# Attention steps run in pairs, with the tails' attention among the first of them and the down projections cut in halves among the up projections

## The chip, the cores and the metric

The kernel runs on the 8 cores of one Trainium2 chip. Cores 0 to 3 are one die, 4 to 7 the other. Each core gets half of the positions of one of the four batch rows and runs the same program on its own data; the cores never talk to each other. The metric is the device time of one execution in microseconds, that of the slowest core. A core has five engines with a program each: TensorE (matmuls and transposes, results in PSUM), VectorE, ScalarE, GpSimd (called POOL in the profile) and SyncE (SP), which here issues nearly all DMAs. They meet through semaphores alone.

## The reference

One layer of an encoder on x (4, 8192, 1024). Half of the mixing is a gated MLP on blocks of 128 positions (A), the other half attention with a forget bias (B):

```python
h = rms_norm(x, norm_mix_g); z = h @ w_in           # 1024 -> 2568 columns
out_a = spatial_gating(gelu(z[:, :512]), gelu(z[:, 512:1024]), ...)
# q, k, v: 8 heads of 64; c = cumsum(log_sigmoid(f_logit))
s = q @ k.T / 8 + c[t] - c[s], where s <= t;  out_b = softmax(s) @ v
x = x + concat(out_a, out_b) @ w_out
a = causal_depthwise_conv(rms_norm(x, norm_ffn_g) @ w_up, width=3) + b_conv
x = x + (silu(a[:, :2816]) * a[:, 2816:]) @ w_down   # d_ff = 2816
out = rms_norm(x, norm_final_g)
```

## The kernel before

A core owns 8 segments of 512 positions and computes keys and values for 16 (its own and those of the core that has the other half). The program has three parts.

*The front* (to line 1353) norms x, multiplies by w_in, does the gated MLP and writes keys, values, queries, the gated MLP's output and bf16 copies of w_out, w_up and w_down to DRAM.

*The tails.* The convolution of a segment needs the two positions before it, which the core doesn't own. For these 2 x 8 positions (NT = 16 in one tile) the attention is computed first, by itself: for each of the four pairs of heads hp, `h_scores(hp)` multiplies 64 blocks of keys by 16 queries for the two heads e in turn (line 1369, after a mask matmul, line 1363), VectorE adds the bias (line 996), ScalarE takes the exponential (line 704), and `h_values(hp)` multiplies by the values (line 1380). Keys and values of a pair of heads come in loads of 2 MB each (`load_h`, lines 471 and 472) into two buffers. Results are transposed (line 1391) and copied (line 706), and only then does TensorE start the steps.

*The steps.* The attention is swept in 1152 steps: segment i has 4 pairs of heads with 8i + 8 blocks of 128 keys, one block a step. In step s TensorE multiplies one block of keys by the 512 queries for both heads (line 1408, two matmuls with 64 rows each, in the two halves of the array's rows; at the last four blocks also a mask, line 1413), ScalarE takes the exponential of both (line 800), and TensorE multiplies by the values, eight matmuls of 65 columns (line 1428). Values are scaled ahead in chunks of four steps, one half by VectorE (line 1033), one by POOL (line 1196). After the last block of a pair of heads VectorE normalises (lines 1046 to 1051).

Between the steps TensorE does the linear work of earlier segments, unit by unit, in the order of a list that class Plan builds. A unit has an entry in the list and uses one of two PSUM banks in turn; the next but one has to wait till it is emptied (semaphore s_le). Units are: OT (transposes of the attention's output), WO (output projection, 8 matmuls of 512 columns, line 1469; WH the same for the tails), T (transposes of the normed rows, line 1478), TH and AT (the tails' up projection, 16 small matmuls, line 1497), UP (up projection, 8 matmuls, line 1511) and DN (down projection, 22 matmuls, line 1521). For an UP unit ScalarE copies PSUM to AG (line 776), VectorE does the three taps of the convolution (lines 1132, 1136, 1139), ScalarE a tanh (line 790), and VectorE the gate (lines 1086, 1089) into ACTT, one of 22 column tiles; chunk j here means UP units (j, 0) and (j, 1) with the gate. POOL copies the two halo columns (line 1214). For WO and DN units VectorE adds PSUM to x (line 1080). ScalarE's squares (lines 719, 727) and a chain of small VectorE operations (lines 822 to 827) give the norms' factors, and lines 1065 and 1075 apply them. For AT units VectorE masks the result into AHALO (lines 1120, 1122).

The list is spread evenly: one unit of cost is one matmul of 512 columns, `target(s)` says how many units must be done after step s, beginning at step 36, such that everything ahead of the transposes OT of segment 7 is done with the last step. The engines that empty banks are told by `fin`, the step in which a unit is complete, and do it so many steps later, in a fixed order between their own step work. What follows, from OT of segment 7 on (its WO, DN of segment 6, T, UP and DN of segment 7), runs after the steps.

## Time and profile before

| | us |
|---|---|
| median of three runs | 2989.5 (2988.5 to 3093.9) |
| the profiled execution | 2985.8 |
| its spans, the eight cores | 2971.7 to 2984.2 |
| TensorE busy | 2501.7 (84%) |
| VectorE busy | 1948.0 (65%) |
| ScalarE busy | 1806.0 (61%) |
| POOL busy | 539.9 (18%) |

The profile is of the slowest core (core 6). A span is the time from its first to its last instruction. Busy times are sums over the whole span; PE is TensorE, PEld its loading of weights, DVE VectorE, ACT ScalarE. Matmuls are pipelined and their ends are modelled, so the time between two starts says more than a duration. The granted clock is 1.00 at 2.4 GHz and 0.50 at 1.2 GHz.

### The profile page before, as it was taken

What the parts mean: (1) busy time and instruction counts of PE and PEld (TensorE: products, weight loads), DVE (VectorE), ACT (ScalarE), POOL (GpSimd) and SP (SyncE); (2) the same over time, 40 slices, a digit from 0 to 9 for tenths busy, and PEclk for the clock granted to TensorE, in tenths of its full rate; (3) what the DMA queues carried; (4) which work ended last, traced back from release to release, by engine and by line L of the source; (5) the groups of instructions that cost most, each with busy time, mean ns of one, the idle gap of its engine ahead of it and who ended that gap; (6) DMA issues with size and microseconds to landing.
All of it is one profiled execution on the core that took longest, in us unless ns stands there. A gap on an engine that the chain in (4) does not pass through costs nothing.

```text
span 2984.2 us, 66441 instructions; the slowest of 8 cores (2971.7 to 2984.2 us)
## 1 busy us (share of the span) xinstructions
PE 2501.7 (84%) x21326; PEld 1130.8 (38%) x21326; DVE 1948.0 (65%) x3449; ACT 1806.0 (61%) x2347; POOL 539.9 (18%) x650
## 2 busy tenths in 40 slices
PE   3788888864887789889898988998899989888867
PEld 1344444433443334334333433343334334333323
DVE  4666667742367744993698379638954993697584
ACT  3455555421676667777777777677777777775221
POOL 1000000000222222322232223222322232231010
PEclk8899999975889999999999999999999999999999
DMA  9776666527433231532253234314332532342220
GB/s 276 214 216 207 207 210 205 183 92 265 146 89 117 80 98 52 178 102 88 81 165 95 75 119 144 105 46 139 130 99 68 162 112 72 107 139 89 64 92 29
DMA packets 233837, 384.93 MB, mean 129 GB/s; under 512 B 18704, under 2 KB 181008, under 8 KB 230304
## 3 DMA queue, kind: packets, MB, share of 16 engines
q1 hardware_dynamic: 233216, 380.10, 40.7%
q8 instruction: 185, 3.03, 0.4%
q14 instruction: 148, 1.21, 0.1%
q10 hardware_dynamic: 288, 0.59, 0.1%
HBM read 319.15 MB, written 61.47 MB: 128 GB/s over the span
## 4 chain that ended last, share of the span: by engine, by line
PE 40%; DVE 33%; issue 15%; ACT 6%; SPq 3%; DMA 2%; DVEq 2%; ACTq 0%; POOL 0%; PEldq 0%; POOLq 0%
PE PS L1521 10%; DVE Y L1136 8%; DVE Y L1132 8%; PE PS L1428 6%; PE PS L1408 6%; PE PS L1469 4%; PE PS L1257 4%; DVE Y L1086 4%; PE PS L1511 3%; PE PS L1252 3%; DVE VP L1033 2%; ACT AG L776 2%; DVE ACTT L1089 1%; ACT PT L800 1%; DVE X L1075 1%
## 5 line engine op out<-in xcount | busy, mean ns | idle before, releaser
L800 ACT ACTIVATE PT<-PS 128x1024 bf16<-128x1024 f32 (+3 forms) x1152 | 1112.3, 995 | 310.6 <-PE PS L1408 257.8
L1511 PE MATMUL PS<-HT,WR 128*128 128x512 bf16 x2816 | 773.8, 394 | 158.1 <-ACT AG L776 111.5
L1196 POOL TENSOR_TENSOR VP<-VR,WG 128x520 bf16<-128x520 bf16 x288 | 381.2, 1324 | 1286.1 <-ACT WG L713 679.6
L1408 PE MATMUL PS<-QR,KR 64*128 64x512 bf16 (+2 forms) x2304 | 453.3, 389 | 50.8 <-ACT PT L800 49.3
L1428 PE MATMUL PS<-VP,PT 128*128 128x65 bf16 x8832 | 486.1, 198 | 10.8 <-DVE OB L1051 10.3
L1428 PEld LDWEIGHTS PS<-VP,PT 128*128 128x128 bf16 x8832 | 352.6, 99 | 257.6 <-issue 255.3
L776 ACT COPY AG<-PS 128x512 f32<-128x512 f32 x352 | 206.8, 593 | 343.9 <-DVE Y L1086 326.9
L1511 PEld LDWEIGHTS PS<-HT,WR 128*128 128x128 bf16 x2816 | 233.9, 100 | 380.1 <-issue 237.3
L1521 PE MATMUL PS<-WD,ACTT 128*128 128x512 bf16 x1408 | 353.0, 380 | 3.4 <-DVE ACTT L1089 3.3
L1214 POOL COPY AG<-AHALO 128x2 f32<-128x2 f32 x352 | 155.6, 457 | 1042.6 <-DVE Y L1086 748.6
L1033 DVE TENSOR_TENSOR VP<-VR,WG 128x520 bf16<-128x520 bf16 x288 | 206.5, 717 | 182.7 <-PE PS L1428 169.7
L1132 DVE TENSOR_SCALAR Y<-AG,WC,BC 128x512 f32<-128x512 f32 x352 | 283.8, 806 | 54.0 <-ACT AG L776 45.4
L1408 PEld LDWEIGHTS PS<-QR,KR 64*128 64x128 bf16 x2304 | 114.2, 93 | 518.1 <-issue 512.8
L1136 DVE SCALAR_TENSOR_TENSOR Y<-AG,WC,Y 128x512 f32<-128x512 f32 x352 | 276.9, 787 | 38.1 <-DVE Y L1132 1.8
L1139 DVE SCALAR_TENSOR_TENSOR Y<-AG,WC,Y 128x512 f32<-128x512 f32 x352 | 269.7, 766 | 37.5 <-DVE Y L1136 0.9
L1252 PE MATMUL PS<-WIN,HTA 128*128 128x512 bf16 (+1 forms) x1600 | 272.6, 323 | 13.1 <-ACT HTA L611 13.1
L1080 DVE TENSOR_TENSOR X<-X,PS 128x512 f32<-128x512 f32 (+1 forms) x130 | 89.2, 686 | 295.8 <-PE PS L1521 186.8
L1257 PE MATMUL PS<-HTA,WIN 128*128 128x512 bf16 x768 | 186.8, 400 | 36.3 <-DVE VSTG L924 34.9
L1252 PEld LDWEIGHTS PS<-WIN,HTA 128*128 128x128 bf16 x1600 | 123.3, 100 | 145.9 <-issue 33.7
L1521 PEld LDWEIGHTS PS<-WD,ACTT 128*128 128x128 bf16 x1408 | 118.6, 97 | 105.8 <-issue 8.1
L1469 PE MATMUL PS<-WR,OUTT 128*128 128x512 bf16 x512 | 141.1, 400 | 17.6 <-ACT OUTT L744 17.0
L1089 DVE TENSOR_TENSOR ACTT<-Y 128x512 bf16<-128x512 f32 x176 | 121.8, 692 | 19.1 <-DVE Y L1086 0.9
(160 smaller groups left out, 1882.1 us busy)
## 6 DMA issues: line engine op xcount, KB each, us to landing
WR<-wusc SPq DMA_DIRECT2D x176, 512.0 KB, 3.9
VR<-vsc SPq DMA_DIRECT2D x288, 130.0 KB, 2.5
KR<-ksc SPq DMA_DIRECT2D x288, 128.0 KB, 2.2
XA<-x SPq DMA_DIRECT2D x15, 2048.0 KB, 13.6
WST<-w_up SPq DMA_DIRECT2D x44, 512.0 KB, 6.1
WR<-wosc SPq DMA_DIRECT2D x16, 1024.0 KB, 5.3
X<-x SPq DMA_DIRECT2D x8, 2048.0 KB, 8.7
out<-X SPq DMA_DIRECT2D x32, 512.0 KB, 5.0
```

Of the source, the lines that this page charges most:

```text
L776: a.copy(out=AG[u % 4][:, 2:514], in_=bank(b)).then_inc(e, 1)
L800: a.activation(out=PT[s % NPT][:, :, d * 128:512], in_=sc[:, :, d * 128:512], func=AF.Exp).then_inc(s_exp, 1)
L1132: v.tensor_scalar(out=Y[u % 4][:, :], in0=AG[u % 4][:, 2:514], scalar1=WC[:, cj, 2:3], scalar2=BC[:, cj:cj + 1], op0=ALU.mult, op1=ALU.add ...
L1136: v.scalar_tensor_tensor(out=Y[u % 4][:, :], in0=AG[u % 4][:, 1:513], scalar=WC[:, cj, 1:2], in1=Y[u % 4][:, :], op0=ALU.mult, op1=ALU.add ...
L1139: v.scalar_tensor_tensor(out=Y[u % 4][:, :], in0=AG[u % 4][:, 0:512], scalar=WC[:, cj, 0:1], in1=Y[u % 4][:, :], op0=ALU.mult, op1=ALU.add ...
L1196: p.tensor_tensor(out=VP[1][n % NPR][:, :].rearrange("p (b c) -> p b c", b=8), in0=VR[n % NVR][:, :].rearrange("p (b c) -> p b c", b=8), i ...
L1252: i = pe.matmul(b[:, 0:w], lhsT=ht[:, k, t * 128:(t + 1) * 128], rhs=WIN[:, k, c0:c0 + w], start=(k == 0), stop=(k == 7))
L1257: i = pe.matmul(b, lhsT=WIN[:, k, c0:c0 + 128], rhs=ht[:, k, :], start=(k == 0), stop=(k == 7))
L1408: r = pe.matmul(PSUM[:, o + d * 128:o + 512], lhsT=KR[n % NKR][kr, (kb % 4) * 128:(kb % 4 + 1) * 128], rhs=QR[m % NQR][kr, d * 128:512], s ...
L1428: r = pe.matmul(PSUM[:, o:o + 65], lhsT=PT[s % NPT][:, e, q * 128:(q + 1) * 128], rhs=VP[q // 2][n % NPR][:, (kb % 4) * VW + 65 * e:(kb % ...
L1511: r = pe.matmul(b, lhsT=WR[:, q % 4, k * 256 + y * 128:k * 256 + (y + 1) * 128], rhs=HT[:, k, :], start=(k == 0), stop=(k == 7))
L1521: r = pe.matmul(b, lhsT=ACTT[:, k, x * 128:(x + 1) * 128], rhs=WD[:, k, y * 512:(y + 1) * 512], start=(k == 0), stop=(k == NCH - 1))
```

## The change

- **Steps in pairs.** TensorE issues the scores of steps s + 2 and s + 3 together, then values and linear work of s, then those of s + 1. It waits for ScalarE once a pair, for both exponentials. Values follow one step closer (PV_LAG 1 for 2). ScalarE empties banks only after the second exponential of a pair.
- **The tails' attention among the steps.** It is cut into 16 units (pair of heads, half of the keys, head). Unit u has its scores in step 8 + 4u, VectorE's addition at 9 + 4u, the exponential at 10 + 4u and the values at 11 + 4u, in banks 6 and 7, which the linear work doesn't need before step 78. The loads are halved; w_down is loaded at step 76.
- **The plan.** A down projection is cut by its rows: DA takes the first 11 of the 22 tiles, DB the other 11, each with its own addition to x. DA units of a segment stand among its own last up projections, DB units among the first of the next one's. The output projection of the next segment and the transposes T stand among the last chunks too. DN of segment 6 comes ahead of OT of segment 7, so among the steps. The linear work begins at step 78.
- **Norms.** The normed rows have a buffer of their own (HBT); the norm of a segment is worked out during the last chunks of the one before, the final norm in two halves during chunks 5 to 10 of the next.
- **Buffers.** Key and value chunks have 3 buffers (before 4), exponentials 5 (before 6); values are scaled 7 steps ahead (before 5).

```diff
+H_FIRST, H_EVERY, H_UNITS = 8, 4, 16
+H_END = H_FIRST + H_EVERY * H_UNITS + 6
...
+KA = 11
+DB_AT = (1, 2, 3, 4, 5, 6, 7, 8)
+DA_AT = (12, 15, 17, 18, 19, 20)
+OT_AT = 12
+WO_AT = (13, 13, 14, 14, 15, 16, 16, 17)
...
                 c += [(("UP", i, j, a), 8) for a in range(2)]
-            if i + 1 < NS:
+                if 0 < i < NS - 1 and j in DB_AT:
+                    d = DB_AT.index(j)
+                    c.append((("DB", i - 1, d // 2, d % 2), NCH - KA))
+                if j in DA_AT:
+                    d = DA_AT.index(j)
+                    c.append((("DA", i, d // 2, d % 2), KA))
+                if i + 2 < NS:
+                    if j == OT_AT:
+                        c += [(("OT", i + 1, n, 0), 2.2) for n in range(2)]
+                    c += [(("WO", i + 1, d // 4, d % 4), 8) for d in range(8) if WO_AT[d] == j]
+            if i + 2 < NS:
+                c += [(("T", i + 1, t, 0), 2.2) for t in range(2)]
+                c.append((("DA", i, 3, 0), KA))
+                c += [(("T", i + 1, t, 0), 2.2) for t in range(2, 4)]
+                c.append((("DA", i, 3, 1), KA))
...
-    plan = Plan(st, st.last[3] + 5, ("OT", NS - 1, 0, 0))
+    plan = Plan(st, H_END, ("OT", NS - 1, 0, 0))
...
-    NPT, NKR, NVR, NPR, NQR = 6, 4, 4, 3, 3
-    PV_LAG = 2
-    V_AHEAD, WGE_AHEAD, WGD_AHEAD = 5, 8, 11
+    NPT, NKR, NVR, NPR, NQR = 5, 3, 3, 3, 3
+    PV_LAG = 1
+    V_AHEAD, WGE_AHEAD, WGD_AHEAD = 7, 10, 13
...
+                    if u == H_UNITS - 1:
+                        sp.wait_ge(s_obh, 4)
+                        sp.wait_ge(s_oht, 1)
+                        sp.dma_start(out=WD[:].rearrange("p c n -> p (c n)"), in_=wdsc).then_inc(s_wd, 16)
...
+            def tails_exp(u):
+                a.wait_ge(s_sh, u + 1)
+                if u >= 2:
+                    a.wait_ge(s_hpv, u - 1)
+                a.activation(out=PH[u % 2][:, :], in_=SH[u % 2][:, :], func=AF.Exp).then_inc(s_ph, 1)
...
-                upto = plan.done_by(s - 1, lin)
+                upto = plan.done_by(s - 2, lin) if s % 2 else lin
...
+            def h_scores(u):
+                hp, z, e = u // 4, u // 2 % 2, u % 2
...
+                for kb in range(32):
+                    r = pe.matmul(bank(6)[:, kb * NT:(kb + 1) * NT], lhsT=KH[y % 2][kr, kb * 128:(kb + 1) * 128], rhs=QH[kr, hp, :],
+                                  start=False, stop=True, skip_group_check=True)
                 r.then_inc(s_hqk, 1)
...
-                if s >= 2:
-                    pe.wait_ge(s_exp, s - 1)
+                if s >= 2 and s % 2 == 0:
+                    pe.wait_ge(s_exp, s)
...
             scores(0)
-            for s in range(NST + PV_LAG):
-                if s + 1 < NST:
-                    scores(s + 1)
...
+            scores(1)
+            for s in range(0, NST, 2):
+                if s + 2 < NST:
+                    scores(s + 2)
+                    scores(s + 3)
+                if st.steps[s][2] == 0:
+                    run_linear(s)
+                    run_linear(s + 1)
+                    values(s)
+                    values(s + 1)
                 else:
-                    if z >= 0:
-                        values(z)
+                    values(s)
                     run_linear(s)
+                    values(s + 1)
+                    run_linear(s + 1)
```

The instructions of TensorE, in the first segment's steps, before (scores are QR,KR, masks CM,ident, values VP,PT; lines as before the change):

```order
L1428 MATMUL PS<-VP_1,PT 128x65 x6
L1408 MATMUL PS<-QR,KR 128x512 x2
L1428 MATMUL PS<-VP_1,PT 128x65 x4
L1408 MATMUL PS<-QR,KR 128x512 x2
L1428 MATMUL PS<-VP_1,PT 128x65 x2
L1408 MATMUL PS<-QR,KR 128x512 x2
```

And there in the changed kernel, whose lines are others (L1492 scores, L1512 values, L1444 the tails' mask, L1447 their scores, L1460 their values):

```order
L1492 MATMUL PS<-QR,KR 128x512 x4
L1444 MATMUL PS<-MASKH,ident 128x512
L1447 MATMUL PS<-QH,KH 128x16 x32
L1512 MATMUL PS<-VP_1,PT 128x65 x16
L1492 MATMUL PS<-QR,KR 128x512 x2
L1497 MATMUL PS<-CM,ident 128x128 x2
L1492 MATMUL PS<-QR,KR 128x384 x2
L1497 MATMUL PS<-CM,ident 128x128 x2
L1512 MATMUL PS<-VP_1,PT 128x65 x16
L1460 MATMUL PS<-VH,PH 16x65 x32
```

A unit's scores now stand behind the first pair's and its values two steps later; four score matmuls are together where two were.

TensorE in mid program, in an up projection (HT,WR), before:

```order
L1408 MATMUL PS<-QR,KR 128x512 x2
L1428 MATMUL PS<-VP_2,PT 128x65 x8
L1511 MATMUL PS<-HT,WR 128x512 x4
L1408 MATMUL PS<-QR,KR 128x512 x2
L1428 MATMUL PS<-VP_2,PT 128x65 x8
L1511 MATMUL PS<-HT,WR 128x512 x4
```

And after (L1597 up projection, L1608 down projection, WD,ACTT):

```order
L1492 MATMUL PS<-QR,KR 128x512 x4
L1512 MATMUL PS<-VP_0,PT 128x65 x8
L1597 MATMUL PS<-HT,WR 128x512 x3
L1608 MATMUL PS<-WD,ACTT 128x512
L1512 MATMUL PS<-VP_0,PT 128x65 x8
L1608 MATMUL PS<-WD,ACTT 128x512 x4
L1492 MATMUL PS<-QR,KR 128x512 x4
L1512 MATMUL PS<-VP_0,PT 128x65 x8
L1608 MATMUL PS<-WD,ACTT 128x512 x4
L1512 MATMUL PS<-VP_0,PT 128x65 x8
L1608 MATMUL PS<-WD,ACTT 128x512 x2
L1597 MATMUL PS<-HT,WR 128x512 x2
```

Eleven down matmuls now part one chunk of up projection from the next, and the scores come once for two steps.

ScalarE at a segment border, before (L800 exponentials, L757 copies of the transposes T, L727 a square, L713 the weights' exponential):

```order
L800 ACTIVATE PT<-PS 128x1024 x7
L757 COPY HT<-PS 128x8x128
L727 ACTIVATE AG,ST<-X 128x1024
L757 COPY HT<-PS 128x8x128
L800 ACTIVATE PT<-PS 128x1024
L713 ACTIVATE WG<-WG 128x2x96
L757 COPY HT<-PS 128x8x128
```

And after (L858 exponentials, L809 those copies, L824 and L848 copy and tanh of an up projection):

```order
L824 COPY AG<-PS 128x512
L848 ACTIVATE AG<-Y 128x512
L858 ACTIVATE PT<-PS 128x1024 x2
L809 COPY HT<-PS 128x8x128 x2
L858 ACTIVATE PT<-PS 128x1024 x2
L809 COPY HT<-PS 128x8x128
L858 ACTIVATE PT<-PS 128x1024 x2
L809 COPY HT<-PS 128x8x128
L858 ACTIVATE PT<-PS 128x1024 x4
```

The copies stand behind whole pairs of exponentials.

## Rows read from the trace of the kernel before

**Rows 1.** Stretches of the span: busy us by engine, granted clock, DMA share, GB/s.
```profile
659.00:693.00 34.00, 11.88 (x347) 8.98 (x348) 9.54 (x9) 2.11 (x2) 0.00 (x0) 0.50 0.94 304
794.00:2728.00 1934.00, 1725.21 (x15711) 739.47 (x15709) 1325.58 (x2079) 1386.97 (x1750) 494.89 (x583) 0.96 0.34 106
```

**Rows 2.** Same view, columns PE, PEld, DVE, ACT, POOL: four stages.
```profile
849.00:1076.00 227.00, 179.81 (x1777) 81.49 (x1776) 166.47 (x287) 140.63 (x182) 49.89 (x71) 0.91 0.32 98
...
1184.00:1352.00 168.00, 146.22 (x1302) 61.43 (x1302) 152.05 (x219) 122.06 (x166) 50.80 (x68) 0.98 0.44 137
1352.00:1460.00 108.00, 103.77 (x958) 44.97 (x959) 39.66 (x83) 78.71 (x92) 22.95 (x16) 0.98 0.22 65
...
2795.00:2937.00 142.00, 98.25 (x381) 38.82 (x381) 122.82 (x189) 37.57 (x69) 17.45 (x44) 0.89 0.25 82
```

**Rows 3.** Waits from 1184 to 1352: who for whom, us, times, longest.
```profile
ACT AG L776 <- DVE Y L1086: 37.9, 20, 4.1
...
PE PS L1511 <- ACT AG L776: 10.6, 11, 2.8
```

**Rows 4.** Timeline of TensorE in a down projection: start, us, instruction.
```profile
1687.40 0.39 PE L1408 MATMUL PS<-QR,KR 64*128 64x512 bf16 x2
1687.72 0.42 PE L1428 MATMUL PS<-VP,PT 128*128 128x65 bf16 x8
1687.98 1.02 PE L1521 MATMUL PS<-WD,ACTT 128*128 128x512 bf16 x4
...
1703.70 0.39 PE L1408 MATMUL PS<-QR,KR 64*128 64x512 bf16 x2
```

**Rows 5.** The chain that ended last: start, us, what.
```profile
2737.36 16.16 PE PS L1469 x64
2753.52 37.99 PE PS L1521 x176
...
2937.15 33.63 PE PS L1521 x155
```

**Rows 6.** Timeline of TensorE, the first scores.
```profile
752.00 1.04 PE L1408 MATMUL PS<-QR,KR 64*128 64x512 bf16 x4 [0.67 <-ACT OUTTH L706]
753.87 0.61 PE L1408 MATMUL PS<-QR,KR 64*128 64x512 bf16 x2 [0.84 <-ACT PT L800]
```

**Rows 7.** The chain, two chunks of the last up projection.
```profile
2834.86 0.76 DVE Y L1136
2840.79 0.76 DVE Y L1136
```

**Rows 8.** Timeline of ScalarE: a copy, exponentials, idle time before them.
```profile
1562.08 0.59 ACT L776 COPY AG<-PS 128x512 f32<-128x512 f32 x1 [2.05 <-DVE Y L1086]
...
1562.56 1.95 ACT L800 ACTIVATE PT<-PS 128x1024 bf16<-128x1024 f32 x2
...
1704.24 1.02 ACT L800 ACTIVATE PT<-PS 128x1024 bf16<-128x1024 f32 x1 [0.52 <-PE PS L1408]
```

**Rows 9.** Groups of one line (ns: least, median, most); a root chain's first and last.
```profile
L719 ACT ACTIVATE AG<-X x32: 1047/1048/1066, 822.9 to 2765.6; 128x1024 bf16<-128x1024 f32 x32
L719 ACT ACTIVATION_READ_ACCUMULATOR AG<-X x32: 185/192/210, 823.8 to 2766.6; 128x1 f32 x32
...
L1080 DVE TENSOR_TENSOR X<-X,PS x130: 676/687/689, 803.1 to 2970.9; 128x512 f32<-128x512 f32 x128, 16x512 f32<-16x512 f32 x2
...
1729.36 0.17 DVE L1071 TENSOR_SCALAR ST<-ST 128x4 f32<-128x4 f32 x1 [1.18 <-ACT AG L727]
...
1732.34 0.16 DVE L827 SCALAR_TENSOR_TENSOR ST<-ST 128x4 f32<-128x4 f32 x1
```

**Rows 10.** Waits from 849 to 1076, same columns.
```profile
PE PS L1511 <- DVE AHALO L1122: 34.7, 20, 4.5
```

**Rows 11.** The tails: timeline of TensorE, and the group of line 1369.
```profile
668.79 1.87 PE L1363 MATMUL PS<-MASKH,ident 128*128 128x512 bf16 x4 [10.94 <-DMA KH<-ksc]
670.59 1.88 PE L1369 MATMUL PS<-QH,KH 64*128 64x16 bf16 x128
...
735.33 1.86 PE L1363 MATMUL PS<-MASKH,ident 128*128 128x512 bf16 x4 [9.62 <-DMA KH<-ksc]
...
L1369 PE MATMUL PS<-QH,KH x512: 171/171/193, 670.6 to 738.8; 64*128 64x16 bf16 x171
```

380 lines of the change are left out of this document (211 added, 169 removed).

## Prediction

> **What bounds the kernel now.** I read the times of all cores first: the spans lie between 2971.7 and 2984.2 us, so one core's trace stands for all; the slowest is read here, in an execution of 2985.8 us. Then I cut the span into stretches [rows 1]. The front ends near 659. From there to 752 the tails' attention runs alone, with TensorE at half clock much of the time. From 794, where the first linear unit starts, to 2728, where the attention steps end, are 1934 us; the last segment's work takes what is left, 256. So the program is A (659 to 794), B (794 to 2728) and C (the rest), and I sum each by itself.
>
> In B, TensorE is 89% busy, ScalarE 72%, VectorE 69% [rows 1]. No engine is full on average, but the average hides a switch that [rows 2] shows: while up projections run (1184 to 1352) VectorE is busy 152 of 168 us; while output and down projections run (1352 to 1460) it is busy 40 of 108 and TensorE 104 of 108. So up projections are paced by VectorE and down projections by TensorE. The waits say how it reaches TensorE [rows 3]: ScalarE's copy of a finished up projection waits for VectorE's gate (37.9 us in the stretch), the copy stands in ScalarE's queue ahead of the exponentials, and TensorE waits for the copy (10.6 us, and for late exponentials besides). The same two stretches then follow each other to the end of B.
>
> What would TensorE need if nothing held it? [Rows 4] is a stretch of down projections in which it never waits: from 1687.40 to 1703.70 are 11 steps and 41 linear matmuls. One linear matmul is 0.216 us (176 in 37.99 us [rows 5]). So a step's attention costs (16.30 - 41 x 0.216) / 11 = 0.68 us, of which 0.32 lies between the start of the scores and that of the values, 0.26 is values, and the rest, 0.09, stands between the last linear matmul and the next scores.
>
> **The change, stage B.** The order puts the scores of two steps side by side. At 752.00 four score matmuls take 1.04 us where two take 0.61 [rows 6]: the second pair costs 0.43, its bare streaming at the half clock that is granted there, and nothing for getting in and out. At full clock bare streaming is 0.21 against the 0.32 + 0.09 paid now, so a pair of steps saves 0.41 - 0.21 = 0.20 us. I take 0.19; the bounds are 0 and 0.20. The Trainium skill (TensorEngine Tiling, Key Properties) says that a change of tiling mode drains TensorE, which is the mechanism these rows suggest, and by it each pair of steps loses one way in and one way out.
>
> The linear work now starts at step 78 (36 before) and must also hold the down projection of segment 6, so it runs at 4.01 units a step (3.71 before), over 1074 steps, 537 pairs. A pair needs 2 x 0.68 - 0.19 + 8.03 x 0.216 = 2.90 us, together 1557 us. The granted clock is 0.96 over B and 0.98 in both stretches of segment 2 [rows 1, 2]; with 0.975 that is 1597 us. Diagonal steps have a mask matmul more and fewer values, which I let cancel.
>
> Can the others follow? VectorE: 1326 us in B, plus 64 additions more of 0.686 [rows 9] (each down projection's two halves are added apart) = 44, plus one more of the chains of small operations that give the inverse root in each segment (3.1 us each [rows 9], at half width little less), some 15, is 1385 us, 87% of 1597. The highest share it held before was 152 of 168, 90%, so it just fits, if the work is even. It nearly is: a chunk of up projection takes VectorE 5.93 us [rows 7] and was followed at once by the next, 16 units or 4.3 steps; now most chunks have 11 or 8 units of other matmuls behind them (6.7 steps, some 10 us). Not so the chunks 0, 9 to 11 and 21, and the root chains and norms lie on chunks 5 to 10 and 18 to 20: I count 7 us of waiting a segment. ScalarE: 1387 less 40 exponentials of about 1 us that move ahead of B is 1349 us, 84%. But its order is stiffer: two exponentials take 1.95 us [rows 8], start 0.54 after the scores (1703.70 to 1704.24 [rows 4, 8]), and the next pair of scores waits for both. So about 0.4 us of a pair of 2.9 is slack, and copies and gates must fit between: a copy (0.59) with a hyperbolic tangent of like length mostly does, a square (1.05 + 0.19 [rows 9]) behind a copy does not. With 22 tangents and 8 squares a segment I take 10 us. At a border four transposes of 2.2 units each share two banks with a down projection's unit, each waiting for a copy of 1 us: 6 us, and 2 us for the attention's two transposes. Together 25 us a segment (bounds 8, the borders alone, and see the rivals), over 6 segments of steps 236 to 1152: 150 us.
>
> Segment 0 is another matter. Each chunk begins with a halo unit that VectorE must empty, in its order, before TensorE may go on: 34.7 us of waits [rows 10] in 227 us for 22 chunks, 10.3 us a chunk, with VectorE only 73% busy [rows 2]. For chunks 0 to 11 nothing is put in between, so 10.3 stays where the pace would be 18 units, 4.5 steps, 6.6 us: 12 x 3.7 = 44 us. B = 1597 + 150 + 44 = 1791 us, 143 less than before.
>
> **Stage A.** The tails' loads of 2 MB held TensorE four times, for 10.94 us at first and 9.62 at last [rows 11]; that stretch of 93 us goes. The chunks for the first steps are now loaded first, so scores start about 664. Steps 0 to 7 run at ScalarE's pace, 0.54 + 1.95 = 2.5 us a pair: 10 us. Behind the first nine loads 8.9 MB are queued (two units' halves 4.2, weights 2.1, x 2.1, the rest 0.5) and the fourth key chunk stands behind them; at the 304 GB/s of 659 to 693 [rows 1] it lands near 692, needed near 683: 8 us. Then 16 units of the tails, one in four steps. In the pair that holds a unit, TensorE does scores (0.5 to 1.0), values (0.3), the mask and 32 small matmuls (about 1.3), VectorE the addition (0.7, as a 512 wide one [rows 9]), ScalarE the unit's exponential ahead of the pair's second one: 0.6 + 1.0. Nothing overlaps: 4.4 to 5.4 us. The other pair takes 2.5 to 2.9. I take 7.6 for four steps, 122 us in all. Six more steps, 8 us. Then WD (5632 KB, 19 us at the same 304 GB/s) goes out at step 76, and SP, which waits for the tails' transposes, holds the key and value loads behind it; rings are 3 deep now and cover 6 steps of 1.4 us: 10 us. A ends at 664 + 10 + 8 + 122 + 8 + 10 = 822, 28 later than before. Bounds: 797, if units hide in ScalarE's shadow and no load is late, and 850.
>
> A rule speaks against the new order inside a unit. The rows: with the two heads' small matmuls in turn, 128 take 1.88 us, 15 ns each; now 32 of one head follow each other in one half of the rows. The value matmuls, all with the same rows, take 32 ns each (eight in 0.26 us [rows 4]), so I took 32 x 0.03 = 1 us. A single load and matmul, without any overlap, would be 171 ns [rows 11], 5.5 us a unit. That upper end is a rival below. It is what the Trainium skill (TensorE: Matmul & The Clock Gate, The mechanism) would have: weight loads overlap matmuls in flight only for other row groups.
>
> **Stage C.** From the last scores (2727.1) to the output projection (2737.36) 10 us and that projection's 16.16 stay [rows 5]. The down projection of segment 6 (37.99 us [rows 5]) is gone; with it goes the cover of the norm: addition 0.7, square 1.2, root chain 3.1 [rows 9], four multiplications 5, a transpose and its copy 1.5, together 12 us in the open. The up projections took 142 us at VectorE's pace [rows 2], of which 2 were the wait for the last gate; the six halves' additions mixed in add 4: 144. Of the last down projection only 88 matmuls stand at the end, 19 us for 33.63 [rows 5], then 14 as before. 10 + 16 + 12 + 144 + 19 + 14 = 215 us, against 257 from 2727.1 to 2984.2.
>
> The sum: 822 + 1791 + 215 = 2828 us of span, and 1.6 around it: **2830 us**. The profiled execution took 2985.8 and the median is 2989.5, so the two may be compared directly: 5.3% less.
>
> **The rivals.**
> *All stalls vanish.* A at 797, B with the segment's 25 us down to the 8 of its borders (1597 + 44 + 48 = 1689), C 212: 2700 us. For it: TensorE stayed full in [rows 4]. Against it: there VectorE had two thirds free. Chance 0.20.
> *ScalarE paces the pairs.* If copies that wait for a gate push each pair to 3.4 us, B is 537 x 3.4 + 44 + 48 = 1918, the time 2957: within 2%. For it: such a wait is 2.05 us long in one row, right ahead of two exponentials [rows 8]. Chance 0.14.
> *The same mechanism, fully open, ends slower.* If nothing of ScalarE's linear work hides, a pair is 2.5 + 0.79 (average work) + 0.6 (a wait of 2 us a chunk) = 3.9 us, B 2186, the time 3225. It decides at 3.46 us a pair for no gain and 3.57 for a loss of 2%. Against it: in the up stretch of [rows 2] 352 matmuls at 3.71 a step took 168 us, 3.5 for two steps, with that wait in every chunk of 16 units; now most chunks are longer. Chance 0.06.
> *The tails' matmuls go one by one.* 4.3 us more a unit, 69 in all: 2899. Chance 0.07.
> *Nothing is evened out.* Steps keep the 1934 / 1114 = 1.736 us of before: B 1864, the time 2903. Against it: the two kinds of stretches have different limits in [rows 2]. Chance 0.05.
> The forecast keeps 0.48, with 2780 to 2890 as its own range.
>
> **How the numbers follow.** About 2% is what a measurement of this kernel can tell from no change; it lies at 2930 and 3049. Below 2930 are nearly all of the forecast, the first rival, most of the two at 2900 and a little of the 2957: 0.80. Within 2%: 0.15. Slower: 0.05. For 8 in 10 I leave out half of the fast rival, below 2710, and the slow one with a third of the 2957, above 2955. The lower bound of the pairs' saving, none, would add 537 x 0.19 = 102 us, 2932, and the bounds of stage A 25 less or 28 more; all of that lies inside.
>
> **What would show it.** The step of 78 (first attention transposes) near 822; from there to the last scores about 1790 us; four score matmuls in a row starting every 2.9 to 3.1 us, with 0.53 to the values; VectorE's busy share nearly even, near 77%; 10 us a chunk in the first segment's early chunks; after the steps 215 us, without a run of 176 down matmuls. Wrong would be: exponentials that start over 0.6 us after the scores in most pairs, long waits of TensorE for ScalarE, a stretch of tails under 90 or over 150 us, key chunks that are waited for in mid program.

## The result, and the profile after

The changed kernel takes 3027.9 us (median of 4 executions) where the kernel before, run beside it, takes 2993.1: the ratio is 1.012, 95% interval 1.0084 to 1.0157. It is 1.2% slower, within the 2%, where I forecast 2830 us and 5.3% faster. One execution of each kernel ran far longer (3093.9 and 3145.0 us; in the latter one die was granted a clock of 0.79 for 0.91), and ratios leave such slow executions out. The profiled execution took 3024.1 us. The three stages of the prediction, here for the slowest core (columns: busy us of TensorE, its weight loads, VectorE, ScalarE, GpSimd, with counts; granted clock; DMA share; GB/s; these answer to [rows 1]):

```profile
span 3022.6 us, 65975 instructions; the slowest of 8 cores (3006.9 to 3022.6 us)
665.00:850.00 185.00, 115.76 (x1806) 80.52 (x1823) 52.26 (x112) 80.34 (x104) 25.23 (x19) 0.65 0.45 152
850.00:2806.00 1956.00, 1627.70 (x15163) 756.41 (x15430) 1357.62 (x2200) 1329.54 (x1710) 477.15 (x579) 0.94 0.33 106
2806.00:3022.00 216.00, 149.64 (x671) 65.36 (x682) 158.89 (x278) 54.24 (x94) 16.62 (x40) 0.91 0.22 74
```

| stage | predicted | measured |
|---|---|---|
| first scores | 664 | 665.3 |
| A ends (first attention transposes) | 822 | 849.6 |
| B (to the last scores) | 1791 | 1956.2 |
| C (rest of the span) | 215 | 216.8 |

C and the start are right; A ends 28 us late and B is 165 us longer than forecast. In B this trace lacks some 270 records of matmuls; a run with the same work there (e12 below) has them all and shows TensorE busy for 1660 us, so about 296 us of B are waits, against 209 of 1934 before [rows 1]. Who waits for whom in B (us in all, times, longest; the lines of VectorE and ScalarE are among them because TensorE's go back to them):

```profile
...
DVE Y L1194 <- ACT AG L824: 300.3, 155, 8.9
...
PE PS L1597 <- DVE X L1140: 95.4, 56, 6.6
ACT AG L824 <- DVE Y L1146: 71.9, 29, 7.0
...
PE PS L1512 <- DVE OB L1113: 42.1, 12, 13.1
PE PS L1597 <- ACT AG L824: 39.7, 16, 6.2
...
PE PS L1492 <- ACT PT L858: 30.6, 52, 2.6
PE PS L1597 <- DMA WR<-wusc: 21.2, 5, 5.3
...
PE PS L1539 <- DVE X L1140: 18.6, 6, 4.8
```

Three kinds of hold come of VectorE: up projections wait 95 us for a bank that an addition (L1140) must empty, values wait 42 for the division of the last head pair (L1113), and up projections wait 40 for copies of ScalarE, which themselves wait for VectorE's gate (L1146). Of the rest, scores wait 31 us for exponentials, up projections 21 for weights and the attention transposes (L1539) 19 for additions. Where nothing of this strikes, the pairs run as forecast; here the scores start 2.87 us apart, 0.54 ahead of the values (start, length, instruction on TensorE):

```profile
2014.42 0.60 PE L1492 MATMUL PS<-QR,KR 64*128 64x512 bf16 x4
2014.96 0.42 PE L1512 MATMUL PS<-VP,PT 128*128 128x65 bf16 x8
...
2017.29 0.60 PE L1492 MATMUL PS<-QR,KR 64*128 64x512 bf16 x4
...
2020.15 0.60 PE L1492 MATMUL PS<-QR,KR 64*128 64x512 bf16 x4
```

And this is a hold, in chunks 9 to 12 of a segment. VectorE has a root chain for the final norm (twelve small operations in 3.8 us, of which the first and the last are shown) and two final multiplications (L1135) among the taps:

```profile
1575.66 0.16 DVE L1131 TENSOR_SCALAR ST<-ST 128x2 f32<-128x2 f32 x1
...
1579.34 0.16 DVE L891 SCALAR_TENSOR_TENSOR ST<-ST 128x2 f32<-128x2 f32 x1
...
1582.61 1.28 DVE L1135 SCALAR_TENSOR_TENSOR X<-X,ST,GF 128x1024 f32<-128x1024 f32 x1
...
1587.38 1.28 DVE L1135 SCALAR_TENSOR_TENSOR X<-X,ST,GF 128x1024 f32<-128x1024 f32 x1
...
1600.75 0.54 DVE L1194 TENSOR_SCALAR Y<-AG,WC,BC 128x512 f32<-128x512 f32 x1
...
1602.91 0.68 DVE L1146 SCALAR_TENSOR_TENSOR Y<-AG,Y 128x512 f32<-128x512 f32 x1
1603.70 0.69 DVE L1149 TENSOR_TENSOR ACTT<-Y 128x512 bf16<-128x512 f32 x1
1604.92 0.68 DVE L1140 TENSOR_TENSOR X<-X,PS 128x512 f32<-128x512 f32 x1
```

ScalarE's copy waits for the late gate, TensorE for the copy, and later TensorE's second attention transposes for the addition, which stands behind taps and gate though its matmuls were over at 1600.4:

```profile
1586.75 0.59 ACT L824 COPY AG<-PS 128x512 f32<-128x512 f32 x1 [6.45 <-DVE Y L1146]
```

```profile
1587.76 1.44 PE L1597 MATMUL PS<-HT,WR 128*128 128x512 bf16 x3 [6.20 <-ACT AG L824]
...
1599.57 0.81 PE L1608 MATMUL PS<-WD,ACTT 128*128 128x512 bf16 x3
...
1605.86 0.68 PE L1539 MATMUL PS<-ident,OB 128*128 128x128 bf16 x7 [4.79 <-DVE X L1140]
```

### The profile page after: what moved, and what is told of

The parts are those of the page before. It is cut to its first block, busy times and chain, and to the rows that moved or that the text cites. A ratio compares the mean times of both kernels' runs of the same rounds, so it can differ in the third digit from the quotient of the medians.

```text
span 3022.6 us, 65975 instructions; the slowest of 8 cores (3006.9 to 3022.6 us)
## 1 busy us (share of the span) xinstructions
PE 2407.7 (80%) x20972; PEld 1162.7 (38%) x21326; DVE 1996.1 (66%) x3633; ACT 1785.7 (59%) x2355; POOL 534.0 (18%) x650
## 4 chain that ended last, share of the span: by engine, by line
PE 41%; DVE 27%; issue 16%; ACT 7%; DMA 4%; SPq 2%; DVEq 2%; ACTq 0%; another core or an unknown queue 0%; POOL 0%; PEldq 0%; POOLq 0%
PE PS L1597 11%; PE PS L1492 7%; PE PS L1512 6%; PE PS L1608 5%; DVE Y L1198 5%; PE PS L1338 4%; DVE Y L1194 4%; ACT PT L858 4%; DVE Y L1146 3%; DMA VR<-vsc 3%; PE PS L1555 2%; PE PS L1333 2%; DVE X L1140 2%; ACT AG L824 1%; DVE VP L1095 1%
## 5 line engine op out<-in xcount | busy, mean ns | idle before, releaser
L858 ACT ACTIVATE PT<-PS 128x1024 bf16<-128x1024 f32 (+3 forms) x1152 | 1080.6, 989 | 558.5 <-PE PS L1492 480.4
L1597 PE MATMUL PS<-HT,WR 128*128 128x512 bf16 x2646 | 738.1, 398 | 218.5 <-DVE X L1140 106.1
L1512 PEld LDWEIGHTS PS<-VP,PT 128*128 128x128 bf16 x8832 | 397.9, 101 | 414.8 <-issue 306.1
L1512 PE MATMUL PS<-VP,PT 128*128 128x65 bf16 x8832 | 482.3, 199 | 68.2 <-DVE OB L1113 60.2
L1492 PE MATMUL PS<-QR,KR 64*128 64x512 bf16 (+2 forms) x2304 | 376.4, 397 | 89.2 <-ACT PT L858 77.7
L1194 DVE TENSOR_SCALAR Y<-AG,WC,BC 128x512 f32<-128x512 f32 x352 | 215.8, 613 | 310.2 <-ACT AG L824 305.5
L1597 PEld LDWEIGHTS PS<-HT,WR 128*128 128x128 bf16 x2816 | 241.8, 101 | 443.6 <-issue 285.5
L1608 PE MATMUL PS<-WD,ACTT 128*128 128x512 bf16 x1324 | 352.9, 385 | 25.5 <-ACT HT L809 9.0
L1095 DVE TENSOR_TENSOR VP<-VR,WG 128x520 bf16<-128x520 bf16 x288 | 232.1, 806 | 177.0 <-DMA VR<-vsc 107.0
L824 ACT COPY AG<-PS 128x512 f32<-128x512 f32 x352 | 207.2, 593 | 210.9 <-DVE Y L1146 141.9
L1492 PEld LDWEIGHTS PS<-QR,KR 64*128 64x128 bf16 x2304 | 75.0, 95 | 324.4 <-issue 315.2
L1140 DVE TENSOR_TENSOR X<-X,PS 128x512 f32<-128x512 f32 (+1 forms) x194 | 131.0, 681 | 103.6 <-PE PS L1608 66.8
L1608 PEld LDWEIGHTS PS<-WD,ACTT 128*128 128x128 bf16 x1408 | 120.0, 98 | 130.4 <-issue 41.3
L1149 DVE TENSOR_TENSOR ACTT<-Y 128x512 bf16<-128x512 f32 x176 | 132.1, 751 | 19.9 <-DVE Y L1146 1.9
L1555 PE MATMUL PS<-WR,OUTT 128*128 128x512 bf16 x484 | 128.2, 386 | 5.6 <-ACT OUTT L796 3.9
```

What stands on the lines that cost most here:

```text
L858: a.activation(out=PT[s % NPT][:, :, d * 128:512], in_=sc[:, :, d * 128:512], func=AF.Exp).then_inc(s_exp, 1)
L1095: v.tensor_tensor(out=VP[0][n % NPR][:, :].rearrange("p (b c) -> p b c", b=8), in0=VR[n % NVR][:, :].rearrange("p (b c) -> p b c", b=8), i ...
L1194: v.tensor_scalar(out=Y[u % 4][:, :], in0=AG[u % 4][:, 2:514], scalar1=WC[:, cj, 2:3], scalar2=BC[:, cj:cj + 1], op0=ALU.mult, op1=ALU.add ...
L1492: r = pe.matmul(PSUM[:, o + d * 128:o + 512], lhsT=KR[n % NKR][kr, (kb % 4) * 128:(kb % 4 + 1) * 128], rhs=QR[m % NQR][kr, d * 128:512], s ...
L1512: r = pe.matmul(PSUM[:, o:o + 65], lhsT=PT[s % NPT][:, e, q * 128:(q + 1) * 128], rhs=VP[q // 2][n % NPR][:, (kb % 4) * VW + 65 * e:(kb % ...
L1597: r = pe.matmul(b, lhsT=WR[:, q % 4, k * 256 + y * 128:k * 256 + (y + 1) * 128], rhs=HT[:, k, :], start=(k == 0), stop=(k == 7))
```

## The experiments

Theory 1 lays the loss on the pairs (ScalarE copies late, and its order leaves no room), theory 2 on the plan (half down projections put additions behind taps in VectorE's queue, among other things). Ratios are to the kernel before with their 95% intervals. All stages are of the profiled executions, from the first scores to the first attention transposes of linear work (A), to the last scores (B), to the end (C); "rest" is B less TensorE's busy time. The busy time holds the granted clock too, which in B was 0.93 to 0.96 from run to run. The lag is how many steps back the values are (PV_LAG), 1 where none is given but 2 in the kernel before.

| run | A | B | TensorE busy in B | rest | C | ratio |
|---|---|---|---|---|---|---|
| before | 42* | 1934 | 1725 | 209 | 257 | 1 |
| e3 pairs on the kernel before | 54* | 1905 | 1632 | 273 | 259 | 0.9961 |
| after | 184 | 1956 | 1660 (e12) | 296 | 217 | 1.012 |
| e2b single steps, lookahead 5, lag 2 | 135 | 1976 | 1741 | 235 | 218 | 1.0048 |
| e9 pairs, lookahead 5 | 180 | 1958 | 1659 | 299 | 218 | 1.0102 |
| e10 e13 + ScalarE's two edits | 161 | 1919 | 1652 | 267 | 219 | 0.993 |
| e11 e13 in single steps, lookahead 5, lag 2 | 132 | 1902 | 1724 | 178 | 217 | 0.9764 |
| e12 single steps in A alone | 152 | 1965 | 1660 | 305 | 218 | 1.004 |
| e13 additions, loads, division | 174 | 1878 | 1639 | 239 | 217 | 0.9793 |
| e14 e13 + single steps in A | 149 | 1870 | 1630 | 240 | 216 | 0.9696 |
| e15 e14 + earlier projection | 147 | 1850 | 1623 | 227 | 216 | 0.9622 |
| e16 e15 + covered chunks | 148 | 1848 | 1629 | 220 | 220 | 0.9659 |
| e17 e16 in single steps | 141 | 1906 | 1725 | 181 | 218 | 0.9823 |

(* steps 0 to 35 without the tails, which ran ahead of step 0.)

**Pairs alone, on the kernel before (e3).**

```diff
-            for s in range(NST + PV_LAG):
-                if s + 1 < NST:
-                    scores(s + 1)
...
+            for s in range(0, NST, 2):
+                if s + 2 < NST:
+                    scores(s + 2)
+                    scores(s + 3)
...
-                upto = plan.done_by(s - 1, lin)
+                upto = plan.done_by(s - 2, lin) if s % 2 else lin
```

> The kernel before with the steps in pairs alone (loop of TensorE, the wait of the scores, ScalarE's copies after every second step, normalisation one step after the last values); its plan, its tails and its rings as they were. Pairs free of cost: 2990 minus 105 = 2885 us. Theory 1: in up projections, which VectorE and ScalarE already pace, late copies take the saving back, in down projections it stays (half of the steps): about 2940, within 2960 if the copies cost more. Theory 2: 2885 to 2900, since the old plan has no addition behind taps.

Measured: 0.9961 (0.9941 to 0.998), 2972 us where the kernel before took 2985: an eighth of the 105 us that the pairs were to bring. The timelines of the two kernels show which stretches kept it. First the kernel before: from the first up projection of a segment to its first down projection, and on to the next segment's first up projection (rows of the kernel before that were not shown ahead):

```profile
1180.41 1.01 PE L1511 MATMUL PS<-HT,WR 128*128 128x512 bf16 x2 [1.32 <-ACT HT L757]
...
1378.81 0.38 PE L1521 MATMUL PS<-WD,ACTT 128*128 128x512 bf16 x1
...
1456.93 0.38 PE L1511 MATMUL PS<-HT,WR 128*128 128x512 bf16 x1 [2.03 <-ACT HT L757]
```

And e3, where L1511 and L1521 are the same lines:

```profile
1176.69 1.01 PE L1511 MATMUL PS<-HT,WR 128*128 128x512 bf16 x2 [1.25 <-ACT HT L757]
...
1375.92 0.38 PE L1521 MATMUL PS<-WD,ACTT 128*128 128x512 bf16 x1
...
1388.26 0.61 PE L1408 MATMUL PS<-QR,KR 64*128 64x512 bf16 x4
...
1402.14 0.60 PE L1408 MATMUL PS<-QR,KR 64*128 64x512 bf16 x4
...
1451.44 0.59 PE L1511 MATMUL PS<-HT,WR 128*128 128x512 bf16 x1 [2.94 <-ACT HT L757]
```

The up stretch took 198.4 us before and 199.2 in pairs; the down stretch 78.1 and 75.5. From 1388.26 to 1402.14 are five pairs, 2.78 us each with 37 down matmuls in all: (13.88 - 37 x 0.216) / 10 = 0.59 us of attention a step for 0.68 [rows 4, 5], a pair saves 0.18. So the price is right, TensorE's work in B falls by 93 us (1725 to 1632), and 64 of it are turned into waits: over B, scores wait 92 us for exponentials instead of 43, and up projections 82 for ScalarE's copies instead of 73. In the up stretch VectorE is busy for 165 of 199 us before and 164 of 200 in pairs, and ScalarE's copies wait 38 us for its gates in both; the pairs leave that pace as it was. And the first 36 steps, where ScalarE sets the pace, became 12 us longer (42 to 54).

**Single steps in the new plan (e2, e2b), and the lookahead alone (e9).** e2 puts TensorE's loop, its waits and ScalarE's copies back to single steps.

> The changed kernel with its plan, its tails and its buffers, but with the steps one at a time as before: scores of the next step, values of the step two back, linear work; each score waits for the exponential of the step before last; ScalarE copies after every step what was due one step ago. Prices the pairs inside the new plan. If a pair saves 0.19 us (102 us in stage B) and costs nothing else: 3130 us. Theory 1 (the pairs' late copies cost about what they save): 3028 within 20. Theory 2 (stalls come from the plan, not from the pairs): 3110 to 3140, with TensorE's waits for VectorE's additions still near 95 us.

Measured: 3309 us, 1.0988. This was a flaw of the experiment: with values two steps back and value chunks prepared 7 steps ahead, a ring of three has no room, and VectorE waits 508 us for TensorE in its multiplications of value chunks (from 850 to 2700):

```profile
DVE VP L1095 <- PE PS L1512: 507.6, 159, 12.5
```

It says nothing on the pairs. e2b has the old lookahead with it (`V_AHEAD, WGE_AHEAD, WGD_AHEAD = 5, 8, 11`), e9 that line alone.

> As e2_singles (the changed kernel's plan, tails and rings, steps one at a time as before), and with it the lookahead of the value chunks, 5 steps as before instead of 7. In e2_singles VectorE waited 508 us in its multiplications of value chunks for TensorE, since 7 steps ahead with values two steps back leaves its ring of three no room; this takes that flaw of the experiment out. A pair's saving alone (84 us of TensorE's work in e3_pairs_before): about 3110 us. Theory 1 (pairs cost the new plan about what they save): 3028 within 20. Theory 2 (the waits come from the plan): 3100 to 3130, with TensorE's waits for VectorE's additions near or above 95 us.

> The changed kernel with the lookahead of value chunks and weights of the kernel before (5, 8 and 11 steps instead of 7, 10 and 13), pairs kept. It is the second edit in the run of single steps that took 3006 us, and separates it from the first. If single steps by themselves were what made that run 20 us faster than the changed kernel: within 8 us of 3026 here. If the lookahead did it: near 3005.

Measured: e2b 1.0048 (1.0032 to 1.0064), e9 1.0102 (1.0085 to 1.0119). The lookahead is worth little; single steps make the changed kernel about 0.5% faster. Between e2b and e9 the stages part it: in B the pairs gain 18 us (TensorE's work falls by 82, waits grow by 64), in A they lose 45 (135 against 180). The two differ in more than the pairs: e2b takes the values two steps back, e9 one. And the plan with its halves has, without any pairs, 235 us of waits in B, more than the 209 of the plan before. So both theories hold a part, and "evening out" gave TensorE nothing as long as the additions stood where they did.

**ScalarE's side: copies after every step (e1), the split wait (e4), both (e5).**

```diff
-                upto = plan.done_by(s - 2, lin) if s % 2 else lin
+                upto = plan.done_by(s - 2, lin)
...
-                if s >= 2 and s % 2 == 0:
-                    pe.wait_ge(s_exp, s)
+                if s >= 2:
+                    pe.wait_ge(s_exp, s - 1)
```

> The changed kernel, but ScalarE takes up the copies of finished linear units after every step (units due two steps ago) instead of after every second step only. Theory 1 (late emptying: copies and tangents come once a pair, up to three steps after their matmuls, so that VectorE's additions and TensorE's banks come late): the mean delay of a copy falls by half a step, 0.7 us, for 22 chunks in 7 segments; stage B loses 30 to 60 of its 290 us of TensorE waits: 2970 to 3000 us against 3028. Theory 2 (the plan: a half down projection's addition stands in VectorE's queue behind the taps and the gate of the chunk before, whenever ScalarE copies): within 10 us of 3028.

> The changed kernel, but each score of a pair waits for the exponential that read its own banks (the first for that of two steps ago, the second likewise) instead of the first waiting for both. TensorE can do the first scores of the next pair while ScalarE is still in the second exponential, so ScalarE no longer idles 0.54 us in each pair. If ScalarE's room in a pair is what delays copies (theory 1): 30 to 60 us less, 2970 to 3000. If ScalarE's gap does not matter (theory 2): 3015 to 3028, only part of the 31 us that scores wait for exponentials comes back.

> The changed kernel with both edits of ScalarE's side: copies after every step, and each score of a pair waiting only for the exponential of its own banks. With copies after every step alone, TensorE's waits for additions fell (95 to about 50 us) but its scores waited 132 us for exponentials instead of 31; the split wait should give the second exponential room behind a copy. Theory 1: 20 to 50 us less than 3025, so 2975 to 3005. Theory 2 (what is gained at one wait is lost at the next, since VectorE's queue sets the pace): 3010 to 3028.

Measured: e1 1.0132 (1.0114 to 1.0151), e4 1.0113 (1.009 to 1.0136), no change; e5 1.003 (0.9992 to 1.0069), about 1% less than the changed kernel. In e1 the wait only moved: in B, up projections wait 50 us for additions instead of 95, and scores 138 us for exponentials instead of 31.

```profile
PE PS L1492 <- ACT PT L858: 137.8, 174, 5.6
PE PS L1597 <- DVE X L1140: 50.2, 40, 4.3
```

So copies do come late in pairs, but in pairs ScalarE has no place for them: what is put between the two exponentials holds the next four score matmuls.

**Additions ahead of the taps (e6).** Where a half down projection or an output projection follows a chunk's second up projection, VectorE adds it first:

```diff
+                    if add_first(lin):
+                        if plan.fin[lin + 1] > s - 1:
+                            break
+                        linear(lin + 1)
+                        linear(lin)
+                        lin += 2
```

> The changed kernel, but VectorE takes the addition of the unit that follows a chunk's second up projection (a half down projection or an output projection) ahead of that up projection's taps and gate instead of behind them. Theory 2 (the addition stands in VectorE's queue behind 2.2 us of taps, 1.4 us of gate and their wait for ScalarE's copy, and TensorE's unit after next needs its bank): TensorE's 95 us of up projections waiting for additions and 19 us of attention transposes waiting for them fall below 40; some comes back as waits for gates, and the time is 2950 to 2990 us. Theory 1 (ScalarE's late copies): the wait moves to the copies, 3010 to 3028.

Measured: a span of 2965.8 for 3022.6 us, B 1894 for 1956; two executions took 2962 and 2967 us (too few for an interval). It is the largest step of all, as theory 2 expected. The waits (up projections are now L1616, scores L1511, values L1531):

```profile
PE PS L1511 <- ACT PT L858: 59.9, 70, 2.6
PE PS L1616 <- ACT AG L824: 41.7, 17, 6.2
...
PE PS L1616 <- DVE X L1140: 29.2, 21, 3.4
```

The wait for additions fell from 95 to 29 us, the one for exponentials rose from 31 to 60. No work was taken away; the addition of 0.69 us only stands elsewhere in its queue.

**The loads (e7) and the division (e8).** e7 loads the output projection's inputs and weights at step 22 and x at step 30, and the down projection's weights in 11 pieces; e8 puts the division ahead of the linear units.

```diff
+                if s >= 78 and s % 6 == 0 and (s - 78) // 6 < 11:
+                    z = (s - 78) // 6
+                    sp.dma_start(out=WD[:, 2 * z:2 * z + 2, :].rearrange("p c n -> p (c n)"), in_=wdsc[:, 2048 * z:2048 * z + 2048]).then_inc(s_wd, 16)
```

> The changed kernel with its loads in another order: the output projection's weights and inputs are loaded at step 22 and x at step 30 instead of ahead of step 0, and the down projection's weights go in 11 pieces, one in six steps from step 78, instead of in one load of 5.8 MB at step 76. Expected if the two holes of stage A (17 us before 698.5, and about 15 us of late value chunks behind the large load near 853 to 869) are queueing behind these loads: 25 to 32 us less, 2997 to 3003. If the bytes, not their order, are what is waited for: within 10 us of 3028.

> The changed kernel, but VectorE divides a finished head pair's outputs ahead of the linear units due in that step, as in the kernel before, instead of behind them. TensorE's values wait 29 to 42 us for it after step 78 in the changed kernel and 7 us before. If the place in VectorE's queue is the cause: 15 to 30 us less, 2998 to 3012, with that wait below 15 us. If the wait only moves to the additions that now stand behind it: within 8 us of 3026.

Measured: e7 1.0052 (1.0032 to 1.0071), e8 1.0082 (1.0061 to 1.0102). e8 takes the wait for the division from 42 to 19 us, and the one for additions rises from 95 to 104. e7 takes 16 us from A and 8 from B, e8 13 from B. The two holes that e7 fills, in the changed kernel (VectorE's value chunk and TensorE behind it; then the values behind WD's load, in a stretch with 329 GB/s):

```profile
696.41 0.70 DVE L1095 TENSOR_TENSOR VP<-VR,WG 128x520 bf16<-128x520 bf16 x1 [29.30 <-DMA VR<-vsc]
```

```profile
698.50 1.04 PE L1512 MATMUL PS<-VP,PT 128*128 128x65 bf16 x16 [17.29 <-DVE OB L1113]
...
869.65 1.04 PE L1512 MATMUL PS<-VP,PT 128*128 128x65 bf16 x16 [13.06 <-DVE OB L1113]
```

The view names the division (L1113), but the one ahead of it on VectorE is the multiplication of a value chunk that waited 29.30 us for its load: the key and value chunks of the next steps were queued behind 9 MB.

**Single steps in stage A alone (e12).** In place of the pair loop, steps 0 to 77 take `scores(s + 1)`, `values(s - 1)` and the tails and linear work of s; pairs begin at 78.

> The changed kernel with its first 78 steps (those with the tails' units) one at a time: scores of the next step, values of the step before, tails and linear work; in pairs from step 78 on. Stage A, from the first scores to the first attention transposes, took 184 us in pairs and 135 in the run of single steps at 3006 us. If the pairs make it so (a unit's exponential and addition stand between two exponentials for which the next four score matmuls wait): A falls to 135 to 145, the time to 2980 to 2990. If it was the lookahead of 5 or the values two steps back that did it: A stays near 180, 3020 to 3028.

Measured: 1.004 (1.002 to 1.006), 0.8% less than the changed kernel, all of it in A (184 to 152 us); B is 9 us longer. In A, scores wait 47 us for exponentials in the changed kernel and 3 here. The tails' units show it too. In the changed kernel the value matmuls of the first and the last unit start at 705.19 and 837.92, 8.85 us apart on average; here they start at 703.71 and 813.08, 7.29 apart. Where it goes, in the changed kernel: in the pair with a unit's scores, ScalarE waits for VectorE's addition of the unit before the second exponential of the pair, and TensorE then waits for that. The pair before it holds a unit's value matmuls (L1460) and takes 3.25 us here (711.79 to 715.04).

```profile
718.03 0.63 ACT L756 ACTIVATE PH<-SH 128x512 bf16<-128x512 f32 x1 [1.33 <-DVE SH L1058]
718.57 1.00 ACT L858 ACTIVATE PT<-PS 128x1024 bf16<-128x1024 f32 x1
```

```profile
711.79 1.02 PE L1492 MATMUL PS<-QR,KR 64*128 64x512 bf16 x4 [1.72 <-ACT PT L858]
...
713.18 1.93 PE L1460 MATMUL PS<-VH,PH 128*16 128x65 bf16 x32
715.04 0.69 PE L1492 MATMUL PS<-QR,KR 64*128 64x512 bf16 x4
715.99 0.96 PE L1447 MATMUL PS<-QH,KH 64*128 64x16 bf16 x32 [0.25 <-issue]
...
719.72 0.61 PE L1492 MATMUL PS<-QR,KR 64*128 64x512 bf16 x2 [2.17 <-ACT PT L858]
```

The expectation named 135 to 145; of the 49 us between the changed kernel and e2b, 32 are the pairs' and the other 17 go with the lookahead and the lag, which this run left alone. In e2b the units are 5.98 us apart and their values never wait for ScalarE; here they wait 18 us for the unit's exponential. The lookahead alone (e9) brought the units only from 8.85 to 8.63.

**All together: in pairs (e10), in single steps (e11), in pairs without ScalarE's two edits (e13), and with single steps in A (e14).**

> The changed kernel with five edits together: copies after every step, the split wait of the scores, additions ahead of the taps, loads in another order, the division ahead of the linear units. Alone they gave 30, 60 and 21 us (the last not measured yet). If the waits are separate: 3026 - 30 - 60 - 21 - 15 = 2900. If they share one chain (VectorE's queue): 2930 to 2950.

> The same edits of additions, loads and division with the steps one at a time (lookahead 5, values two steps back, copies after every step). Prices the pairs once VectorE's additions no longer hold TensorE. If pairs then save what TensorE's work shrinks by (84 us in pairs on the kernel before): 60 to 80 us slower than the pairs with the same edits, 2970 to 3000. If single steps keep their advantage of ScalarE's even order: the same or faster, 2900 to 2930.

> The changed kernel with additions ahead of taps, loads in another order and the division ahead of the linear units, steps in pairs, ScalarE copying once a pair as in the changed kernel and no split wait. With those two edits of ScalarE the five together took 2966, and scores waited 119 us for exponentials. If the copies after every step are what costs there: 2962 - 21 - 15 = 2925 (2915 to 2935). If the additions' gain and the others overlap: 2955 to 2966.

> The run before this one with the first 78 steps one at a time. If the pairs cost 40 to 50 us in stage A and save 8 to 20 in stage B: 2925 - 35 to 45, so 2880 to 2890, below the 2917 of single steps throughout. If the additions' order already took out what pairs cost in A: 2915 to 2925.

Measured: e10 0.993 (0.9913 to 0.9946), e11 0.9764 (0.9745 to 0.9784), e13 0.9793 (0.974 to 0.9845), e14 0.9696 (0.9653 to 0.974). With the three edits of additions, loads and division, single steps (e11, with the old lookahead and values two steps back) are no slower than pairs (e13): pairs gain 24 us in B and lose 42 in A. And e11's waits in B, 178 us, are fewer than the 209 of the kernel before, so the new plan does not have to cost TensorE waits; no run has the old plan with these edits. e14 took 2903 us, 13 above the 2880 to 2890 expected: the loads, worth 16 us of A in pairs, bring only 3 where A is in single steps (152 to 149). e10's gains did not add up because of ScalarE's two edits: with the additions in their place, copies after every step only hold the scores, 121 us of B in e10 and 61 in e13 (lines L1514 in both):

```profile
PE PS L1514 <- ACT PT L861: 121.1, 156, 5.6
```

```profile
PE PS L1514 <- ACT PT L861: 60.6, 69, 2.6
```

The same two edits gave 1% beside late additions (e5) and cost 1.4% without them (e10 against e13).

**The output projection one chunk earlier (e15), cover for chunks 9 to 11 (e16), single steps again (e17).**

```diff
-WO_AT = (13, 13, 14, 14, 15, 16, 16, 17)
+WO_AT = (13, 13, 14, 14, 15, 15, 16, 16)
...
-KA = 11
+KA = 9
-DA_AT = (12, 15, 17, 18, 19, 20)
+DA_AT = (10, 11, 15, 17, 19, 20)
```

> The same four edits, and the output projection of the next segment one chunk earlier at its end (its last unit behind chunk 16 instead of 17). The up projection of chunk 18 waits 3.4 to 5.3 us in five segments for weights whose place in the ring comes free only when that last unit is done. Expected: those 19 us of waits for weights go, 15 to 20 us less than the run before this one; if VectorE's additions, now two behind chunks 15 and 16 each, take it back, no change within 5 us.

> The run of 2881 us (four edits and the earlier output projection), and the first halves of the down projections begin at chunk 10: they take 9 of the 22 chunks of activations instead of 11, at chunks 10, 11, 15, 17, 19 and 20 instead of 12, 15, 17, 18, 19 and 20. Chunks 9 to 11 have only up projections now, while VectorE has a root chain and two or three final multiplications there: up projections wait 41 us in 17 times for ScalarE's copies, 4.2 to 6.2 us once in each segment. Expected: these waits halve, 15 to 25 us less, 2857 to 2867. If VectorE's total, not its place, is the limit: no change within 5 us.

> The same kernel as e16_four_wo_cover in every edit of loads, additions, division and plan, with lookahead 7 and values one step back, but with single steps throughout and copies after every step: the difference is the price of the pairs in the main stage alone. If pairs still save there (1870 against 1902 us in earlier runs with other lookaheads): 20 to 35 us slower than e16_four_wo_cover. If their saving is all lost to waits: within 10 us of it.

Measured: e15 0.9622 (0.9571 to 0.9674), 2881.5 us, 21 us less than e14, as expected: the wait for weights is gone from B. It is the fastest run, 3.8% below the kernel before. e16 0.9659 (0.9603 to 0.9716) adds nothing, against the 15 to 25 us that I expected: up projections wait 9 us for copies instead of 41, and 61 for additions instead of 31.

```profile
PE PS L1621 <- ACT AG L827: 41.5, 17, 6.2
PE PS L1621 <- DVE X L1143: 31.4, 25, 2.8
```

That was e15; e16:

```profile
PE PS L1621 <- DVE X L1143: 61.2, 36, 4.5
...
PE PS L1621 <- ACT AG L827: 8.9, 9, 1.5
```

e17 0.9823 (0.9759 to 0.9886): with the plan, the orders and the lookahead of e16, single steps and their copies after every step are 1.7% slower (0.9823 / 0.9659), and B takes 1906 us for 1848, at a granted clock of 0.96 in both. That is some 50 us, more than the 20 to 35 expected. Once VectorE's queue holds TensorE less, the pairs keep 58 of the 96 us that they take from TensorE's work; in the changed kernel they kept 18 of 82 (e9 against e2b).

## Why the prediction was wrong, by its own steps

- **The price of a pair** (0.41 less 0.21, I took 0.19): right. 0.18 in e3, and 2.87 us between scores where nothing waits, for 2.90 forecast. Nothing made the pairs slower when they flowed.
- **TensorE's work in B at clock 0.975** (1597 us): the count was right, the clock was not. 1557 / 0.94 is 1656, and the run with all records shows 1660. I had taken the clock of two full stretches of segment 2; [rows 1] had 0.96 for B as it was, and in the changed B it was granted 0.94 (0.89 from 850 to 1180, 0.95 after). That makes 63 us.
- **Stalls of 25 us a segment and 44 in segment 0** (194 us): this is the step that failed. They were 296. I charged the 64 more additions as 44 us of VectorE's time and never asked what they stand behind: TensorE waited 95 us for them in up projections and 19 in attention transposes, where the 7 us of waiting a segment allow 42. e6 gave 60 us back by their order alone. Weights (21 us, gone in e15) and the division (29 us without the hole at 869) were not in the sum at all. ScalarE's part was nearly right, 60 us: scores waited 31 for exponentials and up projections 40 for copies. The chain in segment 0 was charged too high: 9.3 us a chunk from the first to the twelfth gate, not 10.3.
- **VectorE and ScalarE "just fit" at 87% and 84%**: their busy time was right (1358 and 1330 us for 1385 and 1349), and they were 69% and 68% busy because B was longer. The average share was no bound; the places in the queues were.
- **"Nothing is evened out" had 0.05**, at 1.736 us a step. B took 1.82 us a step. e2b shows what it amounts to: the new plan in single steps has more waits (235 us) than the old (209), and e3 that the old one's up stretches take pairs for nothing.
- **Stage A**: 28 us too short. The units took 22 us more than the 122 forecast, 8.85 us each for 7.6. The pair with a unit's scores was nearly right, 5.2 us on average for 4.4 to 5.4, though ScalarE's wait for VectorE (1.33 us in the row at 718.03) stands in it. The step that failed is the other pair, given 2.5 to 2.9 us as if it held nothing: the unit's 32 value matmuls are in it, up to 1.93 us, no term of the sum had them, and it took 3.7 us on average. The load stall was 17.3 us for 8, and steps 0 to 7 took 13.3 for 10. The start and the last six steps add 3; the late values behind WD cost 13 us for 10, but in B, so A is spared those 10. e12 shows that single steps bring a unit to 7.29 us.
- **The tails' small matmuls**: 32 take 0.95 to 1.02 us, as forecast, some 31 ns each. The rival of matmuls one by one (5.5 us a unit) is excluded by the row at 715.99. The Trainium skill (TensorE: Matmul & The Clock Gate, The mechanism) ties overlapping weight loads to other row groups. The direction agrees, 31 ns in one half of the rows for 15 ns with the halves in turn [rows 11]; the price does not, as 31 ns is far from the 171 of a single load and matmul.
- **The drain**: four scores in a row save 0.18 us a pair. The Trainium skill (TensorEngine Tiling, Key Properties) says that a change of tiling mode drains TensorE. A saving from one change in and out less agrees with that; no run here measures the drain by itself.
- **Stage C**: right to 2 us, and by its parts: the up projections took 141 us for 144 and the last 88 down matmuls 19 for 19.

None of the rivals was this case, and a result within 2% had 0.15. The nearest in time, ScalarE pacing every pair at 3.4 us (2957), has another mechanism: the pairs were not slow where nothing held them, they were interrupted. The forecast's sum, 2828, missed by 63 (clock), 102 (waits in B), 28 (A) and 2 (C), together the 195 us up to 3022.6.

Not settled: why the clock granted in B was 0.94. It was 0.96 again in e15, with 227 us of waits, but also in e1, with 315, so the sum of waits does not explain it, and no run changed the clock alone. Open as well is what of the 17 us between stage A in e12 and in e2b belongs to the lag; the lookahead brought 4 us in pairs (184 to 180 in e9), and was not tried alone in single steps.

## What to carry to other kernels

An average busy share below 90% says that an engine can do the work, not that it does it in time: when a change puts short operations that free a buffer into another engine's in-order queue, write down what each stands behind and when its buffer is next wanted, and try the cheap fix, its place in the queue, before judging the change. A saving on the engine that waits is worth what the others leave of it: here the same pairs kept 18 us, or 58, of some 90, and cost 32 where ScalarE set the pace. Price an edit in the company it will have; copies after every step with the split wait helped by 1% beside late additions and hurt by more than that once those were mended.
